# Prefix keys, values and states computed inside the S5 recurrence of a hybrid decoder layer

**Profile.** One profiled execution on the slowest core, in us unless ns is written; L12 is line 12 of the kernel. 1 busy time (PEld: TensorE's weight loads), 2 busy tenths in 40 slices (PEclk: granted clock), 3 DMA queues, 4 the chain that ended last, 5 costly groups with the idle time before them and its releaser, 6 DMA issues.

```text
span 2115.8 us, 32511 instructions; the slowest of 8 cores (2104.5 to 2115.8 us)
## 1 busy us (share of the span) xinstructions
PE 1844.4 (87%) x12048; PEld 1011.2 (48%) x12048; DVE 847.3 (40%) x1558; ACT 461.0 (22%) x1086; POOL 274.0 (13%) x267
## 2 busy tenths in 40 slices
PE   1789333497999998979999999999999999999997
PEld 1456222243444444434554554555455455545653
DVE  6488588732535353522515113211411221131127
ACT  3454521131424342411310000000000000000114
POOL 3002000000313131211010120121021012101100
PEclk9999566699999999989999999999999999999999
DMA  9752004635657477457174983598099539728604
GB/s 216 162 164 89 12 2 80 91 93 116 103 111 104 105 109 151 95 163 93 20 107 54 139 121 39 87 120 113 1 127 117 76 52 147 101 20 119 61 14 166
DMA packets 307641, 204.24 MB, mean 97 GB/s; under 512 B 219296, under 2 KB 278560, under 8 KB 303776
## 3 DMA queue, kind: packets, MB, share of 16 engines
q0 software_dynamic: 258688, 104.87, 42.6%
q1 hardware_dynamic: 48800, 97.31, 14.9%
HBM read 279.19 MB, written 27.82 MB: 145 GB/s over the span
## 4 chain that ended last, share of the span: by engine, by line
PE 55%; ACT 0%; issue 0%; DVE 0%; DVEq 0%; ACTq 0%
PE ps L1375 32%; PE ps L1399 16%; PE ps L1352 6%; PE ps L244 0%; PE ps L1388 0%; DVE actT L1440 0%; ACT sil L1490 0%; ACT sqs L1497 0%; DVEq L1297 0%; ACT mixT L276 0%; ACT small L1504 0%; DVE small L1463 0%; DVE small L1466 0%; DVEq L1439 0%; ACTq L1489 0%
## 5 line engine op out<-in xcount | busy, mean ns | idle before, releaser
L1375 PE MATMUL ps<-mixT,wgu 128*128 128x384 bf16 x4224 | 689.0, 326 | 1.5 <-ACT mixT L276 1.3
L1375 PEld LDWEIGHTS ps<-mixT,wgu 128*128 128x128 bf16 x4224 | 413.1, 98 | 275.9 <-issue 1.8
L1399 PE MATMUL ps<-w,actT 128*128 128x512 bf16 x1584 | 342.8, 379 | 9.6 <-DVE actT L1440 9.6
L1440 DVE TENSOR_TENSOR actT<-sil,ps 128x384 bf16<-128x384 f32 x132 | 73.2, 555 | 598.1 <-ACT sil L1490 598.1
L1409 DVE TENSOR_TENSOR xn<-xn,ps 128x512 f32<-128x512 f32 x252 | 171.9, 687 | 260.7 <-PE ps L1399 177.3
L1490 ACT ACTIVATE sil<-ps 128x384 f32<-128x384 f32 x132 | 64.8, 491 | 908.2 <-PE ps L1375 908.2
L1399 PEld LDWEIGHTS ps<-w,actT 128*128 128x128 bf16 x1584 | 154.5, 98 | 197.3 <-issue 11.8
L1326 POOL DMA_DIRECT2D wgu<-w_f x88 | 101.0, 1153 | 596.7 <-PE ps L1375 533.2
L1026 PE MATMUL ps<-wkv,hTp 128*128 128x512 bf16 x512 | 117.4, 384 | 24.3 <-DMA hTp<-hT_d 12.2
L360 PE MATMUL ps<-ring,wblk 128*128 128x384 bf16 (+1 forms) x768 | 124.7, 323 | 15.6 <-DMA wblk<-w_in 13.6
L1039 PE MATMUL ps<-wqg,hTo 128*128 128x512 bf16 x576 | 136.5, 382 | 0.0
(11 more groups left out here) (210 smaller groups left out, 1565.3 us busy)
## 6 DMA issues: line engine op xcount, KB each, us to landing
wgu<-w_f POOLq DMA_DIRECT2D x88, 512.0 KB, 8.5
w<-w_f POOLq DMA_DIRECT2D x11, 2048.0 KB, 17.3
xa<-xs SPq DMA_DIRECT2D x17, 1024.0 KB, 8.2
hTp<-hT_d SPq DMA_DIRECT2D x32, 512.0 KB, 4.9
xn<-xs SPq DMA_DIRECT2D x9, 1024.0 KB, 9.0
y<-yo SPq DMA_DIRECT2D x18, 512.0 KB, 2.7
hT_d<-ring SPq DMA_DIRECT2D x17, 512.0 KB, 7.6
wqg<-w_in POOLq DMA_DIRECT2D x8, 1024.0 KB, 11.8
```

Of the source, the lines that this page charges most:

```text
L1375: ins = pe.matmul(ps[pb + x][:, 0:cn], wgu[fc % 3][:, k, x, :], h2T[:, k, c0:c0 + cn], start=(k == 0), stop=(k == 15))
L1399: ins = pe.matmul(ps[4 + cb][:], actT[k][:, ri * 128:(ri + 1) * 128], w2[:, k, cb * 512:(cb + 1) * 512], start=(k == 0), stop=(k == G - 1))
L1440: v.tensor_tensor(out=actT[fi][:, c0:c0 + cn], in0=sil[n % 2][:], in1=ps[(n % 2) * 2 + 1][:, 0:cn], op=ALU.mult).then_inc(s_act, 1)
```

**Old kernel.**

| what | value |
|---|---|
| time, median of 3 runs | 2123.81 us (2123.35 to 2128.29) |
| profiled execution: time / span of its slowest core | 2117.44 us / 2115.8 us |
| spans of the eight cores | 2104.5 to 2115.8 us |
| granted TensorE clock, mean of each core | 0.950 to 0.954 |
| TensorE matmuls busy | 1844.4 us (87%) |
| VectorE / ScalarE / GpSimd busy | 847.3 / 461.0 / 274.0 us |
| projection of prefix tiles in the retention (L1026 on hTp) | 512 matmuls, 117.4 us |

**Computes.**

```python
    u, q, k, v, g = jnp.split(h @ w_in, [...], axis=-1)
    qh = rotary(heads(q), pos)
    kh = rotary(heads(k), pos) * (RET_HEAD_DIM ** -0.5)
    vh = heads(v)
...
    def step(r, inp):                                   # retention, per chunk of 128 positions
        qc, kc, vc = inp
        scores = jnp.einsum('bhnd,bhmd->bhnm', qc, kc) * mask
        o = jnp.einsum('bhnm,bhme->bhne', scores, vc) + jnp.einsum('bhnd,bhde->bhne', qc, r) * q_decay
        r_new = r * chunk_decay + jnp.einsum('bhmd,bhme->bhde', kc * k_decay, vc)
        return r_new, o
```

**Change tried.** The prefix tiles of all four head pairs (32 tiles) are taken out of the retention stage. TensorE computes one of them behind each of the first four output groups of a step of the recurrence and the remaining ones behind the last group (steps 0 to 3 get 10, 10, 9 and 3 tiles); ScalarE evicts them there, VectorE rotates the keys at fixed places between its scan operations. The state of each pair is kept as a bf16 pair Rhi + Rlo, and the retention begins each head pair by adding both through the identity matrix into PSUM bank 7. The outputs of S5 use one PSUM bank instead of two. The retention loop has 9 tiles a pair instead of 17; its own transposed tiles and tables are loaded during the GLU. Weights for key and value come in halves (`load_half`) during the recurrence; several buffers are placed elsewhere.

```diff
 # sync queue, recurrence
-                sp.wait_ge(s_y, 12)
-                for n in range(4):
-                    sp.dma_start(out=hTp[n][:], in_=hT_d[n]).then_inc(s_hTp[n], 16)
+                for n in range(32):
+                    if n in (1, 2):
+                        sp.wait_ge(s_si, 8)
+                    elif n == 3:
+                        sp.wait_ge(x_p, 1)
+                    elif n in (4, 5):
+                        sp.wait_ge(s_y, 6)
+                    elif n in (18, 19):
+                        sp.wait_ge(s_y, 12)
+                    elif n:
+                        sp.wait_ge(x_p, n - 1 if n < 18 else n - 3)
+                    sp.dma_start(out=hTx[XSLOT[n]][:], in_=hT_d[n % 8]).then_inc(s_hTx[XSLOT[n]], 16)
+                    if n >= 3:
+                        sp.wait_ge(xd_k, n - 2)
+                    sp.dma_start(out=xtab[n % 3][:], in_=rotd[n % 8]).then_inc(s_xtab[n % 3], 16)
...
 # gpsimd queue, recurrence
+                g.wait_ge(s_si, 8)
+                g.wait_ge(x_p, 3)
+                load_half(g, xw[1], s_kvw[0], XPAIR[1], 0, 0)
+                g.wait_ge(s_y, 6)
+                load_half(g, xw[1], s_kvw[0], XPAIR[1], 0, 1)
+                g.wait_ge(x_p, 8)
+                load_half(g, xw[2], s_kvw[1], XPAIR[2], 0, 0)
                 g.wait_ge(s_y, 12)
-                for x in range(2):
-                    load_pair(g, 0, 1, x)
+                load_half(g, xw[2], s_kvw[1], XPAIR[2], 0, 1)
+                g.wait_ge(x_p, 16)
+                for half in range(2):
+                    load_half(g, xw[3], s_kvw[0], XPAIR[3], 0, half)
...
 # TensorE, recurrence
+                def pre_state(n):
+                    pi, t = divmod(n, 8)
+                    pe.wait_ge(xd_k, n + 1)
+                    pe.wait_ge(xa_v, n + 1)
+                    if t == 0 and pi:
+                        pe.wait_ge(xd_R, pi)
                     for x in range(2):
+                        X = slice(x * 128, (x + 1) * 128)
+                        ins = pe.matmul(ps[7][:, X], xkh[n % 2][:, X], xvh[n % 2][:, X], start=(t == 0 and x == 0),
+                                        stop=(t == 7), skip_group_check=True)
+                    ins.then_inc(x_s, 1)
+
+                def pre_tile(n):
+                    pi, t = divmod(n, 8)
+                    if t == 0:
+                        pe.wait_ge(s_kvw[(pi + 1) % 2], 64 * (pi // 2 + 1))
+                    if n >= 2:
+                        pe.wait_ge(xa_k, n - 1)
+                        pe.wait_ge(xa_v, n - 1)
+                    pe.wait_ge(s_hTx[XSLOT[n]], 16 * XUSE[n])
+                    for k in range(16):
+                        ins = pe.matmul(ps[5 + n % 2][:], hTx[XSLOT[n]][:, k, :], xw[pi][k // 8][:, k % 8, :],
+                                        start=(k == 0), stop=(k == 15))
+                    ins.then_inc(x_p, 1)
+                    if n:
+                        pre_state(n - 1)
...
                 for cp in range(4):
-                    if cp < 3:
-                        state_in(cp + 1, 0)
-                        state_in(cp + 1, 1)
-                    out(cp)
+                    n = XFROM[cp]
+                    more = cp < 2
+                    if more:
+                        state_in(cp + 2, 0, 0)
+                    for g in range(4):
+                        out(cp, g)
+                        if n + g < XFROM[cp + 1]:
+                            pre_tile(n + g)
+                    if more:
+                        state_in(cp + 2, 0, 1)
+                    out(cp, 4)
+                    if more:
+                        state_in(cp + 2, 1, 0)
+                    out(cp, 5)
+                    for i in range(n + 4, XFROM[cp + 1]):
+                        pre_tile(i)
+                    if more:
+                        state_in(cp + 2, 1, 1)
+                pre_state(31)
...
 # VectorE, recurrence
+                def pre_rotate(upto):
+                    while kd.n < upto:
+                        n = kd.n
+                        if n:
+                            v.wait_ge(xd_k, n)
+                        v.wait_ge(xa_k, n + 1)
+                        v.wait_ge(s_xtab[n % 3], 16 * (n // 3 + 1))
+                        if n >= 2:
+                            v.wait_ge(x_s, n - 1)
+                        x4 = xkx[n % 2][:].rearrange("p (a h f) -> p a h f", a=2, h=2)
+                        A, B = [b[:].rearrange("p (a h f) -> p a h f", a=2, h=2) for b in (xrA, xrB)]
+                        v.tensor_tensor(out=A, in0=x4, in1=xtab[n % 3][:, 0].unsqueeze(1).unsqueeze(1).broadcast_to([128, 2, 2, 64]),
+                                        op=ALU.mult)
+                        k = kc.on(v.tensor_tensor(out=B, in0=x4[:, :, ::-1, :],
+                                                  in1=xtab[n % 3][:, 1:3].unsqueeze(1).broadcast_to([128, 2, 2, 64]), op=ALU.mult))
+                        v.wait_ge(xd_c, k)
+                        kd.on(v.tensor_tensor(out=xkh[n % 2][:], in0=xrA[:], in1=xrB[:], op=ALU.add))
+                        if n % 8 == 0 and n:
+                            pre_rest(n // 8 - 1)
...
-                def turn_in(cp, wz):
+                def turn_in(cp, wz, n):
                     w, r = flat(wz), flat(rt)
                     tt(r, w[:, :, ::-1], table(E8s, cp, 2), ALU.mult)
+                    if cp and wz is wzp:
+                        pre_rotate(n - 1)
                     tt(w, w, table(E8c, cp, 2), ALU.mult)
+                    if cp:
+                        pre_rotate(n + (1 if wz is wzr else 0))
                     tt(w[:, :, 0], w[:, :, 0], r[:, :, 0], ALU.add)
                     tt(w[:, :, 1], w[:, :, 1], r[:, :, 1], ALU.subtract)
+                    if cp and wz is wzr:
+                        pre_rotate(n + 2)
...
 # TensorE, retention: the start of a head pair
+                def seed(hp):
+                    if hp:
+                        pe.wait_ge(a_R, 9 * hp)
+                    pe.matmul(ps[7][:, 0:256], ident[:], Rhi[:, (hp - 1) % 4, :], start=True, stop=False, skip_group_check=True)
+                    pe.matmul(ps[7][:, 0:256], ident[:], Rlo[:, (hp - 1) % 4, :], start=False, stop=False,
+                              skip_group_check=True).then_inc(p_kv, 1)
...
                     for k in range(16):
-                        h = hTp[c % 4][:, k, :] if t < 8 else hTo[:, t - 8, k, :]
-                        ins = pe.matmul(ps[n % 2][:], h, wkv[hp % 2][:, k, :], start=(k == 0), stop=(k == 15))
+                        ins = pe.matmul(ps[n % 2][:], hTo[:, r, k, :], wkv[hp % 2][k // 8][:, k % 8, :],
+                                        start=(k == 0), stop=(k == 15))
```

More of the change, by code:

```diff
@@ L171, in build @@
         diag = sb("diag", [128, 8, 2, 128], BF16)
+        cnt_t = sb("cnt_t", [128, TC])
+        xkd = sb("xkd", [128, 8, 8])
+        xkh = [sb("xkh%d" % i, [128, 256], BF16) for i in range(2)]
+        xvh = [sb("xvh%d" % i, [128, 256], BF16) for i in range(2)]
+        xtab = [sb("xtab%d" % i, [128, 3, 64]) for i in range(3)]
+        Rhi = at(base + 124928, "Rhi", [128, 4, 256], BF16)
+        Rlo = at(base + 133120, "Rlo", [128, 4, 256], BF16)
+        xkx = [at(gnw_base + 1024 * i, "xkx%d" % i, [128, 256]) for i in range(2)]
+        xrA, xrB = [at(gnw_base + 2048 + 1024 * i, "xr%d" % i, [128, 256]) for i in range(2)]
         rt = at(gam_base, "rt", [128, 2, 2, 8, TC])
@@ L184, in build @@
+        XSLOT = [(4, 5, 6, 4)[i] if i < 4 else i % 2 if i < 16 else i % 4 for i in range(32)]
+        XUSE = [XSLOT[:i + 1].count(XSLOT[i]) for i in range(32)]
         s_kvw = [sem("wkv%d_in" % i) for i in range(2)]
         s_qgw = [sem("wqg%d_in" % i) for i in range(2)]
[L186 to L193, removed]
@@ L195, in build, with load_half @@
-        s_id, s_lam, s_gam, s_misc, s_bc, s_s5i = [sem(x + "_in") for x in ("id", "lam", "gam", "misc", "bc", "s5i")]
+        s_hTx = [sem("hTx%d_in" % i) for i in range(7)]
+        s_xtab = [sem("xtab%d_in" % i) for i in range(3)]
+        x_p, x_s, xa_k, xa_v, xa_R, xd_k, xd_c, xd_R = [sem("pre_" + x) for x in (
+            "kv_proj", "state", "k_ev", "v_ev", "R_hi", "k_rot", "k_chain", "R_lo")]
+        def load_half(g, w, done, hp, part, half):
+            for x in range(2):
+                c0 = ((2048, 3072), (1024, 4096))[part][x] + hp * 256
+                g.dma_start(out=w[half][:, :, x * 256:(x + 1) * 256],
+                            in_=w_in[half * 1024:half * 1024 + 1024, c0:c0 + 256].rearrange("(k p) c -> p k c", p=128)
+                            ).then_inc(done, 16)
@@ L196, in build @@
+        s_id, s_lam, s_gam, s_misc, s_bc = [sem(x + "_in") for x in ("id", "lam", "gam", "misc", "bc")]
         s_xa = [sem("xa%d_in" % i) for i in range(2)]
@@ L381, in _, with state_in @@
                             ins.then_inc(s_wt, 1)
-                def state_in(cp, part):
+                def state_in(cp, part, x):
```

(158 more changed lines are left out.)

440 lines of the change are left out of this document (225 added, 215 removed).

**Estimate beforehand.** The prediction took VectorE to limit the recurrence and TensorE the retention. Removing about 157 us from the retention and adding 67 us (52 for three steps, 15 at the end) gave -90 us: 2034 us, range 2008 to 2064.

**Outcome.** Run time went down by 3.6%.

The changed kernel takes 2047.87 us, median of 4 runs (2043.22 to 2049.82), against 2124.93 us for the kernel before in the same comparison (2123.35 to 2128.29, 4 runs). The ratio is 0.9639, 95% interval 0.9626 to 0.9653: 3.6% faster, 77 us.

A forecast was written before the change was run, and what follows sets the result against it.

The forecast's parts named there:

- the retention drops from 460 to about 303 us: Retention stage, where TensorE is the limit: without 32 prefix tiles it needs about 303 us, removing about 157 us.
- The price of an own tile: Retention: an own tile alone costs (109 - 8 x 4.35) / 9 = 8.2 us.
- the list of what goes: Retention: 32 prefix tiles of 4.35 us, 139 us in all, a 10.28 us wait and some start-up.
- The remainder: Retention: fill and drain, counted within the about 303 us for 36 own tiles of 8.2 us.
- The sum of the items: Retention: 139 us of prefix tiles plus the 10.28 us wait, besides some start-up of the first pair.
- each of the three steps takes 60 us: Recurrence: about ten tiles fill TensorE and VectorE to 55 us each; with mutual waits, 60 us a step.
- three steps cost 52 us more: Recurrence: added cost of three steps that grow from 41 us to 60 us each.
- the 5 us allowed: Recurrence step: taken as 60 us rather than 55 us, for the engines' waits for each other inside a tile.
- three tiles and the last state cost 15 us more at the end: After the recurrence's last step: three tiles between the output groups and the state drained, 15 us more.
- the late half of one pair's weights: Recurrence: one pair's second half starts only after an output group and may stall TensorE some 5 us.
- The strongest way to the other side: Recurrence: half clock, serialised tiles, late weights, some 11 us a tile, ending near 2320 us; slower given 0.03.
- The two terms of the forecast: Retention, -157 us; recurrence with its end, +67 us; the sum is -90 us.

**Why the prediction was right, and where its sizes were off.**

The forecast was 2034 us, 90 us less, in a range of 2008 to 2064; measured 2047.87, 77 us less. Its direction and its reason held: prefix tiles go from a stage where TensorE is the limit (the retention) to one where it idles for VectorE (the recurrence).

The main cause of the 77 us is this overlap, and it is shown. With the same tiles in series behind the recurrence's scans, and the new retention kept, the kernel took 2101 us where the change takes 2043 and the kernel before 2119.5 on the same scale: 58 of the 77 us, give or take some 4, are there only if the tiles run beside the scans. In the retention a prefix tile cost 4.6 us in all (148.3 us / 32), in the recurrence 2.4 us (77.0 / 32). The stretch from the first output group of the recurrence to the GLU shows why (mean of the eight cores):

| kernel | length | TensorE busy | TensorE idle | granted clock |
|---|---|---|---|---|
| before | 131 us | 57 us | 74 us | 0.69 |
| changed | 208 us | 172 us | 36 us | 0.93 |
| tiles in series behind the scans | 268 us | 183 us | 85 us | 0.83 |

On core 6 the windows view has, for the kernel before, the changed one and the one with the tiles in series:

```profile
291.60:422.30 130.70, 57.08 (x1213) 36.68 (x1210) 106.82 (x132) 25.77 (x81) 5.63 (x6) 0.67 0.42 70
```

```profile
291.60:502.30 210.70, 171.44 (x1724) 86.76 (x1720) 140.42 (x233) 53.52 (x173) 15.00 (x18) 0.93 0.68 142
```

```profile
283.60:551.00 267.40, 185.14 (x1724) 93.70 (x1720) 143.21 (x233) 54.01 (x173) 16.77 (x20) 0.83 0.60 121
```

The change puts 115 us of TensorE's busy time into the stretch, and the stretch grows by 77: 38 of the 74 us that TensorE idled there are filled. A second effect helps, which the forecast did not have. The projections and state products of the tiles are busy for 130 us, some 14 us more than the 115, because the recurrence's own matmuls take about 43 us instead of 57 at the higher clock. In series these same matmuls take about 54 us.

The other 18 us have two parts, and both are in the series kernel too. The retention lost 148.3 us and the tiles in series added 137.3 (268.1 - 130.8), which leaves 11 us: in series the projections start 3.57 us apart, in the retention 4.35 us apart with another wait of 10.28 us for a tile, and the waits of the series order for weights and tiles (11 to 22 us by core) take part of that back. The other part, 7.7 us, the prediction missed: the change also moves ScalarE's evictions of the matrices `Kop`, with which the outputs are formed (12.45 us), behind the tables `E8s` and `E8c` of sines and cosines. Two lines of VectorE's timeline show it, the first of the kernel before, the second of the changed kernel:

```profile
245.03 0.17 DVE L727 TENSOR_SCALAR L<-E8s 128x8 f32<-128x8 f32 x1 [14.04 <-ACT E8c L540]
```

```profile
236.38 0.17 DVE L861 TENSOR_SCALAR L<-E8s 128x8 f32<-128x8 f32 x1 [1.32 <-ACT E8c L649]
```

VectorE waited 14.04 us for the first table and now waits 1.32; a part of it comes back as a wait of 4.09 us at the second half of the first step, and another part because a group of state inputs of the step after next now stands ahead of the first output group (3.7 us with its wait). The first output group starts 7.7 us earlier on the mean of the cores, counted from the first state inputs. This was read from the traces, no run undid it alone.

Step by step:

- Forecast: the retention drops from 460 to about 303 us, which removes about 157 us. Measured: 310.7 us and 148.3 us. The price of an own tile was right (8.2 us forecast; a pair takes 74 us in both), and so was the list of what goes (139 us of tiles and 10.28 us of waiting, 149 us). The remainder was wrong: 36 tiles of 8.2 us leave 8 us for filling and draining, but the stage lasts about 15 us longer than four pairs of 74 us. Before, four pairs of 109 us and the wait left 13 us, so this remainder was there already and can't be saved. The sum of the items was the better estimate, and the two should have been set against each other.
- Forecast: each of the three steps takes 60 us, in which TensorE and VectorE are both full at 55 us, and three steps cost 52 us more. This is the term that was off most. The steps take 69, 67 and 50 us on the slowest core, 187 us together instead of 180, where they took 118 us before: 69 us more on this core, and some 66 us on the mean of the cores. The 52 us do not follow from the forecast's own figures, since three steps from 41 to 60 us are 57 us; and the third step took 35 us before, not 41. TensorE's 55 us was nearly exact (54.8 and 51.7 us busy), VectorE's was high (51.6, 44.0 and 40.2 us busy). That the two wait for each other held: without the rotations the stretch lost 11.6 us, without most of TensorE's projections 29.8 us, each about a third of the work left out. The waits in the first two steps were larger than the 5 us allowed, 15 us of idle TensorE in each: 5.4 us for a transposed tile that is loaded only after an output group, 10.6 us for weights, and 2 us each for evictions and rotations. The third step has nine tiles and no state inputs and was forecast too long.
- Forecast: three tiles and the last state cost 15 us more at the end. Measured: 24.0 us against 13.2 us, 11 us more.
- Forecast, outside the sum: the late half of one pair's weights may stall TensorE for some 5 us. The wait is 3.8 to 11.2 us by core, and with no weights awaited there the kernel was about 5 us faster.
- The strongest way to the other side was a half clock and tiles in series with their evictions. The clock rose instead of falling: 0.90 to 0.97 in the steps against 0.67, and a tile's 16 matmuls take 3.6 us, but 5.0 to 5.7 us behind the longest waits (5.7 us after one of 5.4 us).

With the forecast sizes replaced by the measured ones: -148.3 + 77.0 - 7.7 = -79 us. The two terms of the forecast were together 19 us too favourable, and the 7.7 us that nobody had forecast took part of that back, by luck.

**What to carry to other kernels.**

Work of the busiest engine is worth moving when another stage leaves that engine idle for a different one; what it costs there is not its duration but what it adds to the stretch, here 2.4 us for a tile whose projection keeps TensorE busy for 3.6 us. Not all of the idle time can be had: here 38 of 74 us were filled, as two engines that are both nearly full wait for each other. No run tried a number of tiles beside the scans between none and this one. Take the buffers into account as well: a load that has to wait for space, in the middle of a stretch that is now full, held TensorE up by 3.8 to 11.2 us and was worth about 5 us of the kernel's time. When a stage loses part of its work, estimate what goes as a sum of items and as before minus after; here the two differed by 8 us, and the difference was a drain that stays.

**What the runs showed of the hardware that was not expected.**

TensorE's own small matmuls became cheaper by company. The 64 matmuls that form the inputs of a state took 2.11 us in the kernel before, behind 21 us of idle time, at a granted clock of 0.50 (375 to 378 us); the same group took 1.18 us in the changed kernel, behind the tiles, at 1.00 (427 to 429 us). The clock makes the difference and not the kernel: in the kernel before such a group took 1.18 us too where it came soon behind the output groups (311 to 314 us, clock 1.00).

```profile
375.77 2.11 PE L401 MATMUL ps<-uT,Wop 32*128 32x144 bf16 x64 [20.96 <-ACT wzs L512]
```

```profile
427.31 1.18 PE L451 MATMUL ps<-uT,Wop 32*128 32x144 bf16 x64 [2.54 <-ACT wzs L606]
```

The granted clock of these steps is a mix of two levels, 1.2 and 2.4 GHz: 0.67 of full speed before, 0.90 to 0.97 after, and 0.61 to 0.70 again when 14 of every 16 projection matmuls of the prefix tiles were left out. The Trainium skill, page "TensorE: Matmul & The Clock Gate", section "What's actually happening", says that the gate passes half or all of the pulses depending on how busy the engine has been; the rows agree. The same page's section "Wait — 56ns, not 53.3ns?" gives 215.7 ns from start to start of full-speed matmuls of 512 columns; the traces agree, with 3.45 us from the start of a tile's 16 matmuls to the next operation (594.64 and 598.09 us of the changed kernel, granted clock 1.00), 216 ns each.

The rotation's price was the same in both stages, 0.42 us for each 128x256 f32 operation, although it now runs between scans (mean 424 ns in the retention before, median 425 ns in the recurrence now). The Trainium skill, page "VectorE: DVE Perf Modes", section "The TRN2 errata — SBUF-src ops pay a fixed extra latency per instruction", has (N + 151) / 0.96 ns for an f32 tensor-tensor addition on N elements per partition, checked there at 512 and 2048; by it 256 elements are estimated at 424 ns. This case's multiplications agree, with 0.42 us for 256 and 2.29 us for 2048.
